# Expert rows gathered 128 at a time, and the next item's up projection moved ahead of the down projection

## The chip, the cores and the metric

The kernel runs on one core of a Trainium2 chip. The metric is the device time of one execution in microseconds (us), and the median of several runs is quoted. The trace is one further execution under the hardware profiler.

## What is computed

A block of an encoder on 512 tokens of width 1024, in float32: first a mixer (three gated branches, all fed by one input projection), then a mixture of experts, then a final RMSNorm. The mixture is what matters here. Each token picks one of 4 groups and then 2 of the 8 experts in it, so 1024 (token, expert) assignments fall on 32 experts:

```python
top_logit, top_idx = lax.top_k(exp_logits, TOP_K)           # TOP_K = 2
expert = g_idx[:, None] * EXPERTS_PER_GROUP + top_idx       # 32 experts
...
return (jax.nn.silu(xe @ w1[e]) * (xe @ w3[e])) @ w2[e]     # w1, w3: 1024x512, w2: 512x1024
...
y = jax.ops.segment_sum(yb * slot_w[:, None], slot_tok, num_segments=t + 1)[:t]
```

## The kernel before

The mixer takes the first half of the time and is not touched. Then the routing is worked out on VectorE with a few small products on TensorE, the normed tokens h2 are stored to the DRAM tensor hs, and the expert stage begins.

**Items.** Every expert's assignments are cut into items of at most 64 rows (SLOTS). An expert with up to 64 rows is one item, one with 65 to 128 rows is two, and one without rows is none. There is room for 48 items; the number in use is read from a table (tab) that the routing wrote, and the loops run over pairs of items. A pair shares one tile xg of 128 rows, its first item (s = 0) in partitions 0 to 63 and its second (s = 1) in 64 to 127.

**Row lookup.** Two one-hot tiles are built, is_q (which of the 64 rows of an item) and is_item (which item), and 8 products (L504) give for every row of every item the assignment that sits there. A row that no assignment takes gets a number past the last one. row_x holds the token to gather for each row, clipped to the last token where there is none; row_y holds where to store the result, past the end of the real rows of ys where there is none. After them VectorE works out the table (L1298 to L1311) and raises tab_ready, for which TensorE, ScalarE, GpSimd and SyncE wait.

**Rows in and out.** GpSimd gathers the rows of each item with an indirect DMA from hs (L880) after copying the item's indices to a small tile (L887), so two gathers for a pair. It stores each item's result with two indirect DMAs to ys (L904), one for each half of the columns, in pieces of 512 floats. Items with at most 32 rows (a table, less) move only 32 rows each time; all rows that move, move in full, empty ones too.

**Weights.** The weights of an expert are w13 (w1 and w3 together, 4 MB in two loads of 2 MB, L279) and w2 (one load of 2 MB, L282). There are three buffers for each (RING), expert e in buffer e % 3. SyncE issues the loads in order: first experts 0 to 2, then, in next_expert, for each later expert the first half of w13 when TensorE is half through the up projection of the buffer's last user (m13_half, L305), the second half when it is through (m13_done), and w2 when the down projection is done (y_ps, L310). SyncE waits in that order, so a load whose buffer is free still waits behind one whose buffer is not.

**The item loop on TensorE** (L555 to L573). For item n: up projection of 32 products into mm[s][0] (L524); for the second of a pair, the 8 transposes of the next pair's rows (rows_T, L518); a wait until ScalarE has taken the sigmoid (L764) and VectorE has made two multiplications (L1346, L1348); two transposes of the activated tile (L569); a wait for ScalarE's copy of them (L766); the down projection of 16 products into mm[s][1] (L533). ScalarE then copies the result out (L771) and GpSimd stores it. When all is stored, SyncE loads ys back (got, L324), VectorE adds the two rows of every token, and the final norm follows.

Of the kernel before, what the change touches and what calls it, by code (L numbers as in the profile page):

```python
# [21 lines left out]
I32 = mybir.dt.int32  # L22
# [18 lines left out]
RUN = ITEMS + 4  # L41
RING = 3
# [24 lines left out]
def build(nc, xT, stream, params, wsT, bs, wr, rbias, gfin, w13, w2, consts, out):  # L67
    with ExitStack() as ctx:
# [109 lines left out]
        filled = small_tile("filled", [P, RUN])  # L178
        past = small_tile("past", [P, RUN])
        row_y = small_tile("row_y", [P, RUN, 2], U32)  # L180
        row_x = small_tile("row_x", [P, RUN], U32)
        reach = small_tile("reach", [P, E])
        lessf = small_tile("lessf", [P, RUN])
        less = small_tile("less", [P, RUN], I32)
        item_rows = [small_tile(f"item_rows{s}", [SLOTS, 2], U32) for s in range(2)]
        next_rows = [small_tile(f"next_rows{s}", [SLOTS, 1], U32) for s in range(2)]
# [6 lines left out]
        is_q = at("is_q", [P, 2 * TT, SLOTS], F32, R9)  # L193
        is_item = at("is_item", [P, 2 * TT, RUN], F32, R9 + 4 * KB)
# [14 lines left out]
        ys = nc.dram_tensor("ys", [2 * T + RUN * SLOTS, D], F32, kind="Internal").ap()  # L209
# [3 lines left out]
        def bank(name, shape):  # L213
# [22 lines left out]
            value_scaled""".split()  # L236
# [14 lines left out]
        def _(sp):  # L251
# [46 lines left out]
            def next_expert(i, b):  # L298
# [9 lines left out]
                load13(e, b, 1)  # L308
                sp.wait_ge(w2_ld[b], 16 * i)
                sp.wait_ge(S["y_ps"], done)  # L310
                load2(e, b)

            sp.wait_ge(S["tab_ready"], 1)
            with sp.Fori(1, E // RING) as i:
# [17 lines left out]
        def _(pe):  # L332
# [177 lines left out]
            pairs = pe.value_load(tab[0:1, T_N:T_N + 1], min_val=PAIRS_MIN, max_val=ITEMS // 2)  # L510
# [10 lines left out]
            def up(s, w):  # L521
                for k in range(K):
# [29 lines left out]
            pe.wait_ge(S["xg_ld"], 32)  # L552
            rows_T()
            with pe.Fori(0, pairs) as i:
                for s in range(2):  # L555
                    n = 2 * i + s
                    turn = pe.value_load(tab[0:1, ds(n + T_TURN, 1)], min_val=16, max_val=16 * TURNS)
                    turn13 = pe.snap(turn * 2)
                    buf = pe.value_load(tab[0:1, ds(n + T_BUF, 1)], min_val=0, max_val=RING - 1)

                    pe.wait_ge(S["xgT_ready"], i + 1)
                    by_buffer(buf, turn13, w13_ld, up, s)
                    if s == 1:

                        pe.wait_ge(S["xg_ld"], i * 32 + 64)
                        rows_T()
                    pe.wait_ge(S["eact_ready"], n + 1)
                    for c in range(2):
                        last = nc.tensor.transpose(st[s][:, c * P:(c + 1) * P], eact[s][:, c * P:(c + 1) * P], ident)  # L569
                    last.then_inc(S["eactT_ps"], 1)  # L570
                    pe.wait_ge(S["eactT_ready"], n + 1)
                    by_buffer(buf, turn, w2_ld, down, s)
# [3 lines left out]
        def _(act):  # L576
# [183 lines left out]
            pairs = act.value_load(tab[0:1, T_N:T_N + 1], min_val=PAIRS_MIN, max_val=ITEMS // 2)  # L760

            def item(s, n, stored):
                act.wait_ge(S["m13_done"], n + 2)
                A(esig[s][:, :], mm[s][0][:, 0:FF // 2], ACT.Sigmoid).then_inc(S["esig_ready"], 1)  # L764
                act.wait_ge(S["eactT_ps"], n + 1)
                A(eactT[s][:, :, :].rearrange("p a b -> p (a b)"), st[s][:, 0:2 * P], ACT.Copy).then_inc(S["eactT_ready"], 1)  # L766

# [5 lines left out]
            for s in range(2):  # L773
                item(s, s, None)
            with act.Fori(1, pairs) as i:
                for s in range(2):
                    item(s, 2 * i + s, 32 * i)
# [9 lines left out]
        def _(pool):  # L787
# [88 lines left out]
            def half_empty(n):  # L876
                return pool.value_load(less[0:1, ds(n, 1)], min_val=0, max_val=1) == 1

            def fetch_rows(s, rows):
                nc.gpsimd.indirect_dma_start(  # L880
                    xg[s * SLOTS:s * SLOTS + rows, :], None, hs[:, :],
                    bass.IndirectOffsetOnAxis(ap=next_rows[s][0:rows, :], axis=0),
                    bounds_check=T - 1).then_inc(S["xg_ld"], 16)

            def rows_of(n, s):

                nc.gpsimd.tensor_copy(next_rows[s][:, :], row_x[0:SLOTS, ds(n, 1)]).then_inc(S["x_rows"], 1)  # L887
                pool.wait_ge(S["x_rows"], n + 1)
                pool.sem_inc(S["x_fetch"], 1)

            def fetch_pair(i):

                short = [half_empty(2 * i + s) for s in range(2)]
                pool.wait_ge(S["xgT_ps"], i)
                for s in range(2):
                    rows_of(2 * i + s, s)
                    with pool.If(short[s]):
                        fetch_rows(s, SLOTS // 2)
                    with pool.Else():
                        fetch_rows(s, SLOTS)  # L900

            def store_rows(s, rows):
                for j in range(2):
                    nc.gpsimd.indirect_dma_start(  # L904
                        ys_halves, bass.IndirectOffsetOnAxis(ap=item_rows[s][0:rows, j:j + 1], axis=0),
                        ey[s][j * SLOTS:j * SLOTS + rows, :], None,
                        bounds_check=2 * (2 * T + RUN * SLOTS) - 1).then_inc(y_st[s], 16)

            def store(n, s):

                short = half_empty(n)
                pool.wait_ge(S["y_copied"], n + 1)
                nc.gpsimd.tensor_copy(item_rows[s][:, :], row_y[0:SLOTS, ds(n, 1), :].rearrange("p a j -> p (a j)"))\  # L913
                    .then_inc(S["y_rows"], 1)
                pool.wait_ge(S["y_rows"], n + 1)
                pool.sem_inc(S["y_store"], 1)
                with pool.If(short):
                    store_rows(s, SLOTS // 2)
                with pool.Else():
                    store_rows(s, SLOTS)  # L920

            pool.wait_ge(S["rows_stored"], 16 * TT)
# [4 lines left out]
            for n in range(4):  # L927
# [514 lines left out]
```

## Time and profile before

| | us |
|---|---|
| median of 3 runs | 1227.3 (1226.41 to 1228.67) |
| the profiled execution, its own time | 1224.88 |
| its span, first to last instruction | 1223.1 |
| TensorE busy / VectorE / ScalarE / GpSimd | 1093.1 / 457.6 / 286.8 / 462.0 |
| mean granted TensorE clock | 0.956 of 2.4 GHz |

The busy times are sums over the whole span; which engine or queue ends a stage has to be read from that stage. The expert stage runs from about 690 us of the span to about 1193 us.

### The profile page before, as it was taken

To read this page: it belongs to the slowest core of one execution; us is meant where nothing else is said; L and a number is where in the kernel's file an instruction comes from. 1 tells how busy PE (TensorE), PEld (TensorE's weight loads), DVE (VectorE), ACT (ScalarE), POOL (GpSimd) and SP (SyncE) were. 2 spreads that over 40 slices of the span, in tenths; PEclk is the share of its full clock that TensorE was granted. 3 is DMA by queue.
4 is the path that set the end of the run, shared out by engine and by line. 5 is a ranking of instruction groups with operands and counts; after the bars stand their busy time and mean duration, and the time that the engine had idled before them with its cause. 6 is when DMAs were issued, how large, how long until landed. Compare 5 with 4: busy or idle time off the path is not lost.

```text
span 1223.1 us, 14611 instructions
## 1 busy us (share of the span) xinstructions
PE 1093.1 (89%) x4844; PEld 683.3 (56%) x4845; DVE 457.6 (37%) x705; ACT 286.8 (23%) x362; POOL 462.0 (38%) x460
## 2 busy tenths in 40 slices
PE   7999999999999999999996488888888888888780
PEld 4888888888788888888874233333332333333220
DVE  5999997644465055411214600011000100010005
ACT  5322332223454244322323001011101110010002
POOL 4544566556783455444430222222222222222120
PEclk8999999999999999999998699999999999999895
DMA  6222222222232232232297499999999999999975
GB/s 222 77 96 104 103 103 83 89 103 103 88 118 70 103 143 97 103 106 76 102 392 284 155 389 409 394 401 400 408 391 389 402 409 409 405 412 413 408 283 213
DMA packets 31752, 289.20 MB, mean 236 GB/s; under 512 B 4704, under 2 KB 4848, under 8 KB 12400
## 3 DMA queue, kind: packets, MB, share of 16 engines
q1 hardware_dynamic: 25856, 271.03, 56.5%
q0 software_dynamic: 5872, 17.85, 4.0%
q8 instruction: 14, 0.23, 0.1%
q14 instruction: 10, 0.08, 0.0%
HBM read 278.25 MB, written 10.62 MB: 236 GB/s over the span
## 4 chain that ended last, share of the span: by engine, by line
PE 79%; DVE 6%; DMA 5%; issue 4%; POOL 3%; ACT 3%; SPq 0%; POOLq 0%; DVEq 0%; ACTq 0%
PE mm L524 19%; PE mm L339 15%; PE mm L338 15%; PE mm L340 14%; PE mm L533 11%; DMA ew<-in_w 3%; POOL w_lo L794 2%; PE st L569 1%; DVE eup L1346 1%; DVE eact L1348 1%; ACT esig L764 1%; ACT eactT L766 1%; POOL sqv_sum L836 1%; DMA xt<-in_xT 1%; PE st L456 1%
## 5 line engine op out<-in xcount | busy, mean ns | idle before, releaser
L794 POOL TENSOR_TENSOR w_lo<-w_raw,w_hi 128x512 fp32r<-128x512 f32 x216 | 281.7, 1336 | 241.6 <-ACT w_hi L584 241.6
L524 PE MATMUL mm<-ew,xgT 128*64 128x512 f32 x1152 | 258.9, 602 | 5.7 <-DMA ew<-in_w 3.9
L338 PE MATMUL mm<-h_hi,w_hi 128*128 128x512 f32 x576 | 225.4, 391 | 0.0
L339 PE MATMUL mm<-h_lo,w_hi 128*128 128x512 f32 x576 | 224.3, 389 | 0.0
L340 PE MATMUL mm<-h_hi,w_lo 128*128 128x512 f32 x576 | 224.3, 389 | 0.0
L524 PEld LDWEIGHTS mm<-ew,xgT 128*64 128x64 f32 x1152 | 86.0, 139 | 172.4 <-issue 166.4
L1346 DVE TENSOR_TENSOR eup<-mm,esig 128x256 f32<-128x256 f32 x36 | 15.3, 425 | 440.2 <-ACT esig L764 440.2
L533 PE MATMUL mm<-ew,eactT 128*64 128x512 f32 x576 | 149.4, 666 | 28.6 <-ACT eactT L766 28.6
L1035 DVE SCALAR_TENSOR_TENSOR tr<-zb_pad,par,tr 128x512 f32<-128x512 f32 x232 | 154.8, 746 | 0.0
L584 ACT ACTIVATE w_hi<-w_raw 128x2048 fp32r<-128x2048 f32 x54 | 103.2, 1912 | 115.6 <-PE mm L340 109.2
L338 PEld LDWEIGHTS mm<-h_hi,w_hi 128*128 128x128 f32 x576 | 108.1, 188 | 23.4 <-issue 0.7
L339 PEld LDWEIGHTS mm<-h_lo,w_hi 128*128 128x128 f32 x576 | 108.1, 188 | 23.2 <-issue 0.7
L340 PEld LDWEIGHTS mm<-h_hi,w_lo 128*128 128x128 f32 x576 | 108.1, 188 | 22.7
L533 PEld LDWEIGHTS mm<-ew,eactT 128*64 128x64 f32 x576 | 43.8, 152 | 111.1 <-issue 111.1
L913 POOL COPY item_rows<-row_y 64x2 uint32 x36 | 6.5, 181 | 227.3 <-ACT ey L771 227.3
L904 POOL DMA_INDIRECT ys<-ey,item_rows x72 | 65.2, 906 | 46.8 <-issue 25.8
L764 ACT ACTIVATE esig<-mm 128x256 f32<-128x256 f32 x36 | 13.8, 384 | 254.4 <-PE mm L524 254.4
L771 ACT ACTIVATE ey<-mm 128x512 f32<-128x512 f32 x36 | 21.5, 597 | 166.5 <-PE mm L533 166.5
L880 POOL DMA_INDIRECT xg<-hs,next_rows x40 | 39.4, 985 | 39.4 <-POOL next_rows L887 25.6
L569 PE MATMUL st<-cst,eact 128*128 128x128 f32 x72 | 15.8, 301 | 31.9 <-DVE eact L1348 31.9
L1161 DVE TENSOR_TENSOR sig<-mm,sig 128x512 f32<-128x512 f32 x16 | 11.1, 692 | 87.0 <-PE mm L340 87.0
L887 POOL COPY next_rows<-row_x 64x1 uint32 (+1 forms) x40 | 8.9, 223 | 90.0 <-PE tr L518 82.6
(261 smaller groups left out, 1186.5 us busy)
## 6 DMA issues: line engine op xcount, KB each, us to landing
ew<-in_w SPq DMA_DIRECT2D x96, 2048.0 KB, 24.9
w_raw<-in_stream SPq DMA_DIRECT2D x54, 1024.0 KB, 4.8
got<-ys SPq DMA_DIRECT2D x8, 512.0 KB, 6.8
w_raw<-in_stream SPq DMA_DIRECT2D x4, 512.0 KB, 8.8
xt<-in_xT SPq DMA_DIRECT2D x4, 512.0 KB, 8.6
x1T<-in_xT POOLq DMA_DIRECT2D x1, 2048.0 KB, 10.4
hs<-h SPq DMA_DIRECT2D x4, 512.0 KB, 5.4
out_dram<-x_tok SPq DMA_DIRECT2D x4, 512.0 KB, 2.6
```

The lines of the kernel that those rows point to most:

```text
L338: nc.tensor.matmul(acc[:, :], w_hi[s][:, j, k, :], hi[:, k, :], start=(k == 0), stop=False)
L339: nc.tensor.matmul(acc[:, :], w_hi[s][:, j, k, :], lo[:, k, :], start=False, stop=False)
L340: last = nc.tensor.matmul(acc[:, :], w_lo[s][:, j, k, :], hi[:, k, :], start=False, stop=(k == K - 1))
L524: last = nc.tensor.matmul(mm[s][0][j * SLOTS:(j + 1) * SLOTS, :], xgT[:, k, s * SLOTS:(s + 1) * SLOTS], ew13[w][:, k, j, :], start=(k == 0 ...
L533: last = nc.tensor.matmul(mm[s][1][j * SLOTS:(j + 1) * SLOTS, :], eactT[s][:, c % 2, (c // 2) * SLOTS:(c // 2 + 1) * SLOTS], ew2[w][:, c, ...
L569: last = nc.tensor.transpose(st[s][:, c * P:(c + 1) * P], eact[s][:, c * P:(c + 1) * P], ident)
L584: A(w_hi[s][:, :, :, :], w_raw[s][:, :, :, :], ACT.Copy).then_inc(S["w_hi_ready"], 1)
L794: last = TTo(w_lo[s][:, :, at_k, :], w_raw[s][:, :, at_k, :], w_hi[s][:, :, at_k, :].bitcast(F32), ALU.subtract)
L880: nc.gpsimd.indirect_dma_start(xg[s * SLOTS:s * SLOTS + rows, :], None, hs[:, :], bass.IndirectOffsetOnAxis(ap=next_rows[s][0:rows, :], ax ...
L904: nc.gpsimd.indirect_dma_start(ys_halves, bass.IndirectOffsetOnAxis(ap=item_rows[s][0:rows, j:j + 1], axis=0), ey[s][j * SLOTS:j * SLOTS + ...
L1035: STT(conv_acc[s], z, w, conv_acc[s], ALU.mult, ALU.add).then_inc(S["tap_done"], 1)
L1346: TTo(eup[s][:, :], mm[s][0][:, 0:FF // 2], esig[s][:, :], ALU.mult).then_inc(S["eup_ready"], 1)
```

## The change

The two items of a pair are now laid out as 128 rows from the start: is_q has 128 columns, is_item has one column for each of the 26 pairs (RUNS) instead of one for each of the 52 items. One set of 8 products gives the rows to gather for both items of a pair; a second set of 32 products lays the same numbers out for the stores, each item's 64 rows once for each half of the columns. A pair is gathered by one indirect DMA of 128 rows, an item stored by one indirect DMA of 128 pieces. Rows without an assignment have an index past the bound, and the DMA passes over them (oob_is_err=False); the table less and the short forms are gone. xg is cleared once ahead.

On TensorE the up projection of the next item comes ahead of the down projection of this one, and the two transposes of this item's activated tile stand in the middle of the next item's up projection. ScalarE's order follows. On SyncE the w2 of an expert is loaded behind the w13 of the next one.

```diff
-        is_q = at("is_q", [P, 2 * TT, SLOTS], F32, R9)
-        is_item = at("is_item", [P, 2 * TT, RUN], F32, R9 + 4 * KB)
+        is_q = at("is_q", [P, 2 * TT, P], F32, R9)
+        is_item = at("is_item", [P, 2 * TT, RUNS], F32, R9 + 4 * KB)
...
+            def next2(i, b):
...
+                sp.wait_ge(w2_ld[b], 16 * i)
+                sp.wait_ge(S["y_ps"], done)
+                load2(e, b)
...
+            next13(1, 0)
             with sp.Fori(1, E // RING) as i:
-                for b in range(RING):
-                    next_expert(i, b)
-            for b in range(E % RING):
-                next_expert(E // RING, b)
+                next13(i, 1)
+                next2(i, 0)
+                next13(i, 2)
+                next2(i, 1)
+                next13(i + 1, 0)
+                next2(i, 2)
+            next13(E // RING, 1)
+            for b in range(2):
+                next2(E // RING, b)
...
             for a in range(2 * TT):
-                last = nc.tensor.matmul(st[1][0:SLOTS, 0:RUN], is_q[:, a, :], is_item[:, a, :],
+                last = nc.tensor.matmul(st[1][:, 0:RUNS], is_q[:, a, :], is_item[:, a, :],
                                         start=(a == 0), stop=(a == 2 * TT - 1))
             last.then_inc(S["rows_ps"], 1)
+            for s in range(2):
+                at_s = slice(s * SLOTS, (s + 1) * SLOTS)
+                for a in range(2 * TT):
+                    for j in range(2):
+                        last = nc.tensor.matmul(mm[1][1][j * SLOTS:(j + 1) * SLOTS, s * RUNS:(s + 1) * RUNS],
+                                                is_q[:, a, at_s], is_item[:, a, :],
+                                                start=(a == 0), stop=(a == 2 * TT - 1))
+            last.then_inc(S["rows_ps"], 1)
...
                     if k == K // 2 - 1:
                         last.then_inc(S["m13_half"], 1)
+                        if before is not None:
+                            act_T(1 - s, before)
...
+            pe.wait_ge(S["xg_ld"], 16)
             rows_T()
...
+            pe.wait_ge(S["xgT_ready"], 1)
+            up_item(0, 0, None)
...
+            with pe.Fori(0, last_pair) as i:
+                up_item(2 * i + 1, 1, 2 * i)
+                pe.wait_ge(S["xg_ld"], i * 16 + 32)
+                rows_T()
+                down_item(2 * i, 0)
+                pe.wait_ge(S["xgT_ready"], i + 2)
+                up_item(2 * i + 2, 0, 2 * i + 1)
+                down_item(2 * i + 1, 1)
+            n = pe.snap(last_pair * 2)
+            up_item(n + 1, 1, n)
...
+            rows_T()
+            down_item(n, 0)
+            act_T(1, n + 1)
+            down_item(n + 1, 1)
...
+                nc.gpsimd.indirect_dma_start(
+                    xg[:, :], None, hs[:, :], bass.IndirectOffsetOnAxis(ap=rows, axis=0),
+                    bounds_check=T - 1, oob_is_err=False).then_inc(S["xg_ld"], 16)
...
+                nc.gpsimd.indirect_dma_start(
+                    ys_halves, bass.IndirectOffsetOnAxis(ap=item_rows[s][:, :], axis=0), ey[s][:, :], None,
+                    bounds_check=4 * T - 1, oob_is_err=False).then_inc(y_st[s], 16)
...
+            fetch_rows(row_x[:, 0:1])
+            pool.wait_ge(S["xgT_ps"], 1)
+            fetch_rows(row_x[:, 1:2])
...
             with pool.Fori(0, pairs) as i:
-                store(2 * i, 0)
                 fetch_pair(i + 2)
-                store(2 * i + 1, 1)
+                store(i, 0)
+                store(i, 1)
...
+            dve.wait_ge(S["rows_ps"], 2)
+            step(STT(row_y[:, :, :].rearrange("p s i -> p (s i)"), mm[1][1][:, 0:2 * RUNS], 2.0,
+                     half_of[:, :, :].rearrange("p s i -> p (s i)"), ALU.mult, ALU.add))
             step(V.tensor_reduce(itemf[:, :], owner, AX.X, ALU.add))
```

Smaller edits go with these: three constant tiles (to_128, slot_of, half_of) are written on VectorE ahead of the routing by six instructions in place of one, the table gets one more entry (the last pair), the step that clipped row_x and the six that made less are gone, and GpSimd gathers the first two pairs straight from row_x without the copies.

## Rows read from the trace of the kernel before

**Rows 1.** The page: DMA share and rate in 40 slices.
```profile
DMA  6222222222232232232297499999999999999975
GB/s 222 77 96 104 103 103 83 89 103 103 88 118 70 103 143 97 103 106 76 102 392 284 155 389 409 394 401 400 408 391 389 402 409 409 405 412 413 408 283 213
```

**Rows 2.** Stretches: us, busy by engine (x instructions), clock granted to TensorE, DMA share, GB/s.
```profile
730.00:745.00 15.00, 14.03 (x62) 4.90 (x62) 2.04 (x4) 1.36 (x3) 2.75 (x5) 0.89 1.01 428
...
697.70:1183.50 485.80, 422.61 (x1890) 147.61 (x1888) 50.05 (x104) 47.79 (x105) 109.70 (x173) 0.95 1.00 401
678.00:697.70 19.70, 9.77 (x42) 4.84 (x42) 13.27 (x30) 0.00 (x0) 6.05 (x8) 0.54 0.18 58
1183.50:1192.70 9.20, 7.90 (x40) 2.89 (x36) 2.04 (x4) 0.77 (x2) 2.33 (x4) 1.00 0.13 39
```

**Rows 3.** DMA issues of the weights: count, KB each, median us to landing.
```profile
ew<-in_w SPq DMA_DIRECT2D x96, 2048.0 KB, 24.9
```

**Rows 4.** Waits of TensorE: us in total, times, longest us.
```profile
PE st L569 <- DVE eact L1348: 31.9, 36, 1.4
...
PE mm L533 <- ACT eactT L766: 28.6, 36, 1.0
...
PE mm L524 <- DMA ew<-in_w: 3.9, 2, 3.5
```

**Rows 5.** The chain that ended last: start us, us, what.
```profile
1137.90 41.26 DMA ew<-in_w
1179.20 7.11 PE mm L524 x32
1188.97 3.67 PE mm L533 x16
...
1195.87 2.26 DMA ys<-ey,item_rows
```

**Rows 6.** The weight load issued at 930.81 us, from issue to landing.
```profile
DMA to landing us min/median/max: 9.2/9.2/9.2
```

**Rows 7.** Timeline, 677 to 692 us, lookup to first product: start us, us, instructions [idle before].
```profile
677.54 1.95 PE L504 MATMUL st<-is_item,is_q 128*64 128x52 f32 x16 [7.01 <-DVEq L1283]
...
680.29 0.18 DVE L1293 TENSOR_SCALAR row_x<-past 64x52 uint32<-64x52 f32 x1
...
680.62 0.42 DVE L1297 TENSOR_SCALAR row_y<-filled 64x52 uint32<-64x52 f32 x2
...
683.85 1.01 POOL L880 DMA_INDIRECT xg<-hs,next_rows  x1 [0.86 <-POOL next_rows L887]
...
685.87 0.19 DVE L1311 TENSOR_SCALAR tab<-buff 128x48 int32<-128x48 f32 x1
...
687.55 1.97 PE L518 MATMUL tr<-cst,xg 128*128 128x128 f32 x8 [8.07 <-DMA xg<-hs,next_rows]
...
691.38 1.12 PE L524 MATMUL mm<-ew,xgT 128*64 128x512 f32 x2 [1.86 <-DVE xgT L1326]
```

**Rows 8.** Timeline, 1109 to 1131 us: TensorE's work in one pair.
```profile
1112.75 5.29 PE L533 MATMUL mm<-ew,eactT 128*64 128x512 f32 x16 [0.98 <-ACT eactT L766]
...
1117.87 7.03 PE L524 MATMUL mm<-ew,xgT 128*64 128x512 f32 x32
...
1124.84 1.09 PE L518 MATMUL tr<-cst,xg 128*128 128x128 f32 x8
...
1127.34 3.65 PE L533 MATMUL mm<-ew,eactT 128*64 128x512 f32 x16 [0.59 <-ACT eactT L766]
```

**Rows 9.** Stretches with the last two gathers alone, and the last store alone.
```profile
1189.00:1194.00 5.00, 3.62 (x16) 1.08 (x16) 0.00 (x0) 0.60 (x1) 1.92 (x4) 1.00 0.14 52
1195.80:1198.40 2.60, 0.00 (x0) 0.00 (x0) 0.00 (x0) 0.00 (x0) 0.90 (x1) 0.92 0.21 50
```

**Rows 10.** Groups, 690 to 1200 us: count, busy us, mean ns, idle before by releaser.
```profile
L904 POOL DMA_INDIRECT ys<-ey,item_rows x72 | 65.2, 906 | 46.8 <-issue 25.8 <-POOL item_rows L913 21.1
...
L880 POOL DMA_INDIRECT xg<-hs,next_rows x38 | 37.3, 983 | 37.5 <-POOL next_rows L887 23.8 <-issue 13.8
```

More of the change, by code:

```diff
@@ L41 @@
 RUN = ITEMS + 4
+RUNS = RUN // 2
 RING = 3
@@ L177, in build @@
         value = small_tile("value", [P, 2, TT])
[L178 to L186, printed above, removed]
+        filled = small_tile("filled", [P, RUNS])
+        past = small_tile("past", [P, RUNS])
+        row_y = small_tile("row_y", [P, 2, RUNS], U32)
+        row_x = small_tile("row_x", [P, RUNS], U32)
+        item_rows = [small_tile(f"item_rows{s}", [P, 1], U32) for s in range(2)]
+        next_rows = small_tile("next_rows", [P, 1], U32)
+        to_128 = small_tile("to_128", [P, P])
+        slot_of = small_tile("slot_of", [P, RUNS])
+        half_of = small_tile("half_of", [P, 2, RUNS])
         itemf = small_tile("itemf", [P, ITEMS])
@@ L519, in rows_T, with act_T, up @@
                 last.then_inc(S["xgT_ps"], 1)
-            def up(s, w):
+            def act_T(s, n):
+                pe.wait_ge(S["eact_ready"], n + 1)
+                for c in range(2):
+                    last = nc.tensor.transpose(st[s][:, c * P:(c + 1) * P], eact[s][:, c * P:(c + 1) * P], ident)
+                last.then_inc(S["eactT_ps"], 1)
+            def up(s, w, before):
                 for k in range(K):
@@ L550, in by_buffer, with up_item @@
                         products(s, 2)
-            pe.wait_ge(S["xg_ld"], 32)
-            rows_T()
[L554 to L572, printed above, removed]
+            def up_item(n, s, before):
+                turn = pe.value_load(tab[0:1, ds(n + T_TURN, 1)], min_val=16, max_val=16 * TURNS)
+                turn13 = pe.snap(turn * 2)
+                buf = pe.value_load(tab[0:1, ds(n + T_BUF, 1)], min_val=0, max_val=RING - 1)
+                by_buffer(buf, turn13, w13_ld, lambda s, w: up(s, w, before), s)
@@ L771, in item @@
                 A(ey[s][:, :], mm[s][1][:, :], ACT.Copy).then_inc(S["y_copied"], 1)
-            for s in range(2):
-                item(s, s, None)
-            with act.Fori(1, pairs) as i:
-                for s in range(2):
-                    item(s, 2 * i + s, 32 * i)
+            up_sigmoid(0, 0)
+            for n in range(2):
+                copy_T(n, n)
+                up_sigmoid(n + 1, 1 - n)
+                copy_y(n, n, None)
+            last_pair = act.value_load(tab[0:1, T_N + 1:T_N + 2], min_val=PAIRS_MIN - 1, max_val=ITEMS // 2 - 1)
+            with act.Fori(1, last_pair) as i:
+                for s in range(2):
+                    copy_T(2 * i + s, s)
+                    up_sigmoid(2 * i + (s + 1), 1 - s)
+                    copy_y(2 * i + s, s, 16 * i)
+            n = act.snap(last_pair * 2)
+            stored = act.snap(last_pair * 16)
+            copy_T(n, 0)
+            up_sigmoid(n + 1, 1)
+            copy_y(n, 0, stored)
+            copy_T(n + 1, 1)
+            copy_y(n + 1, 1, stored)
             for t in range(TT):
@@ L902, in store_rows @@
[L902 to L911, printed above, removed]
+                    xg[:, :], None, hs[:, :], bass.IndirectOffsetOnAxis(ap=rows, axis=0),
```

109 lines of the change are left out of this document (47 added, 62 removed).

## The prediction

> **What bounds the kernel now.** I read the page's slices first. In the mixer the DMA engines move about 100 GB/s; from the routing's end to near the end of the span their share stands at 90% or more and they move 390 to 413 GB/s [rows 1]. So the expert stage has to be read by its transfers as well as by TensorE. The stretches give the size: in the 485.8 us from 697.7 us, when the first weight load of the loop is issued, to 1183.5 us, when the stream ends, the share is 1.00 and the rate 401 GB/s; in the 19.7 us before it is 0.18, and in the 9.2 us after it 0.13 [rows 2]. 15 us in which nothing but weights moves run at 428 GB/s [rows 2].
>
> TensorE looks just as full: the chain of waits names it for most of the stage. But its waits sum to 31.9 us for VectorE's activation, 28.6 us for ScalarE's copy, and only 3.9 us for weights [rows 4]. The two views agree when the queue is looked at. The chain's last link before the end is a weight load that took 41.26 us from issue to landing [rows 5], where 2.10 MB at 428 GB/s is 4.9 us of work: by then it stands behind some 36 us of other loads, and the median load took 24.9 us [rows 3]. TensorE releases a buffer about as fast as the stream fills one, the queue never runs dry after 698 us, and near the end TensorE has caught up with it. So what sets the end is when the stream starts, how many bytes it has to move at what rate, and what follows its end. TensorE's 60 us of waits are slack, except in so far as they feed the queue.
>
> **The change, part by part.**
>
> *Up ahead of down, w2 behind w13.* This removes the two waits inside an item, up to 60 us of TensorE's time [rows 4]. A pair then needs two ups of 7.03, two downs of 3.65, 1.09 for the row transposes [rows 8], two times about 0.3 for the two transposes of the activated tile (a quarter of those 8) and some 2 us of gaps: 25 us, 18 pairs 450 us. The stream needs more, below, so I cost this at nothing; its cover is the stream, and without it it would be worth some 30 to 60 us. What it triggers is earlier releases, hence a longer queue, not a higher rate. The cost to look for is a dry queue: at an expert with two items SyncE waits for the second item's up, and now the w2 ahead of it waits too. The thinnest place is the load issued at 930.81 us, which landed after 9.2 us, 4.3 us more than its own work [rows 6]. One w2 less in the queue there is 4.9 us; faster items repay it (12.5 us in place of 13.7, the stage's 495 us over 36 items, so some 20 us ahead after the 233 us to that point). Bounds 0 and 5 us; I take 0.
>
> *The tail.* w13 of the last expert now has two loads of w2 behind it, 9.8 us. After its landing come an up of 7.03, row transposes 1.09, a down 3.65, two transposes and their copy with about 1.4, a down 3.65 and some 2 of gaps: 18.8 us, so 9.0 us after the stream. Before, the last up started at 1179.20 and the last down ended at 1192.64 [rows 5], 9.1 us after the stream's end. Bounds: 2 us lost if TensorE is at half clock there (a down then took 5.29 in place of 3.65 [rows 8]), 5 us won if rows and gaps hide; I take 0.5 won. The last item's store is one issue instead of two, 0.9 us and a gap of about 0.3 each [rows 10]: 1.2 won.
>
> *The start.* This lies bare, since the stream waits for the first up. The lookup was 16 instructions in 1.95 us [rows 7], at a clock of 0.54, mostly the lower level of 1.2 GHz [rows 2]. The new first set has 128 columns in place of 64: between 1.95 us and the 16 times 0.246 us of the transposes that load 128 columns (8 in 1.97 [rows 7]), 3.9 us; I take 3.2. The second set, 64 instructions of the old width, costs 64 times 0.122 = 7.8 us, half of it if the clock rises; I take 5.8. The gather doesn't suffer: it loses a copy and its wait and is one issue, against a second issue at 683.85 [rows 7]. But VectorE waits for the second set before row_y, and the whole table stands behind that in its order: 5.4 us from 680.62 to tab_ready at 686.06 [rows 7]. So tab_ready moves to 677.6 + 3.2 + 5.8 + 0.2 + 5.4 = 692.2, and the row transposes from 687.55 [rows 7], where they waited for the gather, to about 692.4: 4.9 us late. The register loads of the first up now stand behind its wait (0.5 to 1 more), and a clock still up from the lookup gives back up to 2.9. Constants (+0.5) and shorter lookup steps on VectorE (-0.3) cancel. I take 4.5, bounds 2 and 7.5. Two w13 in a row then close the hole of some 2.4 us that the queue had up to 715 us: 0.7 won.
>
> *The rows.* The loop's 87 weight loads are 182.4 MB; the stretch moved 401 GB/s times 485.8 us = 194.8 MB [rows 2], so gathers and stores were 12.4 MB, half each. The 1024 assignments at 4 KB, in and out, are 8.4 MB, some 8.2 in the stretch: 4.2 MB, a third, is empty rows. What a byte costs has three readings. At the mean rate 4.2 MB is 10.5 us. By engine time: the last store alone took 0.21 of 16 engines for 2.6 us at 50 GB/s, 67 engine-us per MB, and the last gathers 0.14 for 5 us at 52 GB/s, 43 [rows 9]; so 6.2 MB of each cost (67 + 43) x 6.2 / 16 = 42.6 us, and a third less is 14.4. By what is left over: 485.8 less 182.4 MB at 428 GB/s (426) less the 2.4 us hole is 57 us, a third of it 19.4. I take 14.4, nearest to the operation itself. No row shows a DMA that passes over rows. If an empty row costs as much as a full one (36 stores of 128 pieces and 18 gathers of 128 rows, half as much again as before), the stage loses 22 us instead, by the same rates: the other bound.
>
> Sum: 4.5 - 0.7 - 0.5 - 1.2 - 14.4 = -12.3 us. Against the profiled execution's 1224.9 us that gives 1212.6; the median of the runs stands 2.4 above it, so the forecast is 1215.
>
> How a shorter DMA is spread over the engines is not in the rows, which show their mean share alone. The Trainium skill, in DMA: Bandwidth & Descriptors, "The descriptor swizzle", has a transfer to 128 partitions put partitions 0 to 3 and 32 to 35 on the first engine, and so on by fours. By that rule the saving would be about 0 and the sum +2, 1229: the first rival below. No run here has shown it for an indirect DMA.
>
> **Rivals.**
>
> *The rows that are left sit on few engines.* Rows of an item fill its slots from 0 up, and every weight load needs all engines. Suppose each engine serves fixed slots, four low ones and four from 32 up. Some 1514 stored rows in 36 items mean about 13 items over 32 rows. The first engine then gets 36 x 4 + 13 x 4 = 196 pieces a half: 196 stores of 2 KB at 0.137 us and 98 gathers of 4 KB at 0.175 us (rates of [rows 9]) are 44 us, against 42.6 now. Nothing is saved, sum +2: 1229, or 1226 if the start costs least. For it: equal full rows today, uneven after. Against it: nothing in the rows. It decides from the point where the fullest engine has as much as today's mean.
>
> *Slower: eight neighbouring slots to an engine.* The same place, but the first engine gets up to 8 rows of every item: 288 x 0.137 + 144 x 0.175 = 64.7 us, 22 more than now; some items have fewer than 8 rows, so 12 to 20. It decides where an engine holds more than about five of an item's low rows. Sum +14 to +22: 1241 to 1249.
>
> *Empty rows cost as before,* the change not doing what it says: 2 + 22, 1251. For it nothing, the bytes in the queue's row would tell.
>
> *The queue runs dry* while SyncE waits at an expert with two items: 36 items on 32 experts make about four such places, and one to four times 5 us on top of the forecast is 1220 to 1235. For it the 9.2 us of [rows 6], against it the share near 1.00 through the whole stretch [rows 2].
>
> **How the numbers follow.** A difference below 0.2% (2.5 us) can't be told from no change. Forecast, saving spread over the engines, wholly or with a part lost (8 to 14 us): 0.50, 1205 to 1222. Fixed slots by fours: 0.25, of it 0.06 faster, 0.12 same, 0.07 slower. Eights: 0.11. Empty rows: 0.05. Dry queue: 0.09, of it 0.03 faster, 0.02 same. Faster 0.59, same 0.14, slower 0.27. The forecast's own range is 1205 (saving 19.4, start 2) to 1222; the range over the cases, 1204 to 1237, leaves out the eights and the empty rows.
>
> **What would show it.** Right: the software queue's bytes down by about 5.5 MB, a share near 1.00 from the first issue to the stream's end with a higher rate, TensorE waiting for weights (tens of us) instead of for activations, tab_ready near 692 us and the first up near 696. Uneven engines: bytes down, but a mean share well under 1.00 while TensorE waits for weights. Wrong as a whole: a share under 1.00 while TensorE doesn't wait, for then the queue and not the stream sets the end.

## The result and the profile after

The changed kernel takes 1199.0 us (median of 4 runs, 1196.7 to 1199.5) against 1227.0 for the kernel before beside it: a ratio of 0.9766, 95% interval 0.9749 to 0.9783, so 28 us faster. The forecast was a gain of 12 us, with 1204 us as the low end of the range. The profiled execution took 1196.7 us, with a span of 1194.8 against 1223.1.

The page of the changed kernel, DMA share and rate in 40 slices and the software queue's row (packets, MB, share of 16 engines), answers to [rows 1]:

```profile
DMA  6122222222223132223256749999999999999955
GB/s 227 71 106 107 75 100 106 106 81 95 106 105 106 71 141 105 105 80 105 105 211 290 294 200 425 425 427 425 429 427 426 425 429 426 428 427 427 428 213 215
...
q0 software_dynamic: 6448, 12.36, 2.8%
```

The software queue, which carries the gathers and stores, moved 17.85 MB before and moves 12.36 now: the 5.5 MB that were forecast. But the slices of the expert stage, which read 389 to 413 before, now stand at 425 to 429 throughout. The stream has fewer bytes to move, and it also moves each of them faster.

The stretches of the changed kernel, with the columns of [rows 2]; the last five are its tail in steps of 5 us:

```profile
730.00:745.00 15.00, 14.99 (x74) 5.16 (x72) 2.04 (x4) 1.75 (x4) 3.43 (x5) 1.00 1.01 427
701.80:1158.20 456.40, 417.19 (x1902) 140.14 (x1900) 51.97 (x108) 47.58 (x105) 61.64 (x104) 0.97 0.99 417
678.00:701.80 23.80, 14.58 (x106) 10.31 (x108) 9.27 (x23) 0.00 (x0) 2.08 (x2) 0.54 0.08 25
1158.20:1165.40 7.20, 6.18 (x30) 1.74 (x24) 0.09 (x1) 0.87 (x2) 2.05 (x3) 1.00 0.07 25
...
1135.00:1140.00 5.00, 5.00 (x20) 1.46 (x18) 0.00 (x0) 0.38 (x1) 0.00 (x0) 0.83 1.02 427
1140.00:1145.00 5.00, 5.00 (x26) 1.72 (x24) 0.85 (x2) 0.38 (x1) 0.00 (x0) 1.00 0.88 377
1145.00:1150.00 5.00, 2.71 (x14) 0.72 (x12) 0.00 (x0) 0.60 (x1) 1.16 (x2) 1.00 0.59 249
1150.00:1155.00 5.00, 5.00 (x26) 1.60 (x24) 0.00 (x0) 0.38 (x1) 0.00 (x0) 1.00 0.34 143
1155.00:1160.00 5.00, 5.00 (x28) 1.92 (x24) 2.04 (x4) 0.38 (x1) 1.24 (x2) 1.00 0.13 49
```

The two spans differ by 28.3 us, and the stretches tell where. The stream starts at 701.77 us (the timeline below) in place of 697.69: +4.1. It lasts 456.4 us to its last transfer in place of 485.8 [rows 2]: -29.4. From there to the end of the last down, 7.2 us in place of 9.1: -1.9. The last store is issued 1.9 us after it in place of 3.2: -1.3. The rest is 0.2.

The 29.4 us divide by rates. The 194.8 MB of the old stretch at 427 GB/s, as in the first row here, would have taken 456.2 us, 29.6 less. The new stretch moved 417 x 456.4 = 190.3 MB: 4.5 MB less is another 10.5 us at that rate. That would be 445.7 us, and 10.7 of it came back, 8.6 of them in the tail (225 GB/s over the last 18.2 us): the share falls from 1.02 to 0.13 over 17 us, as it would if some of the 16 engines finish early and others late. e4 below tests that.

The waits of TensorE in the changed kernel (us in total, times, longest us) answer to [rows 4]:

```profile
PE mm L555 <- DMA ew<-in_w: 38.4, 13, 5.5
```

The two activation waits of 31.9 and 28.6 us are gone, the one for weights has grown from 3.9 to 38.4 us. The chain of waits at its end (start us, us, what), to be set beside [rows 5]:

```profile
1111.83 36.27 DMA ew<-in_w
1148.14 3.65 PE mm L555 x16
...
1156.78 3.61 PE mm L566 x16
1161.71 3.67 PE mm L566 x16
...
1167.28 2.37 DMA ys<-ey,item_rows
```

A weight load sets the last up, and the end follows within 20 us of it: the stream still sets the end.

The start in the timeline of the changed kernel, as in [rows 7]:

```profile
677.97 3.61 PE L519 MATMUL st<-is_item,is_q 128*128 128x26 f32 x16 [6.67 <-DVEq L1332]
...
681.51 3.62 PE L526 MATMUL mm<-is_item,is_q 128*64 128x26 f32 x64
...
685.18 0.21 DVE L1344 SCALAR_TENSOR_TENSOR row_y<-mm,half_of 128x52 uint32<-128x52 f32 x1 [2.87 <-PE mm L526]
...
690.40 0.19 DVE L1360 TENSOR_SCALAR tab<-buff 128x48 int32<-128x48 f32 x1
...
691.10 1.94 PE L540 MATMUL tr<-cst,xg 128*128 128x128 f32 x8 [5.97 <-DVEq L1361]
...
696.29 12.25 PE L555 MATMUL mm<-ew,xgT 128*64 128x512 f32 x48 [3.25 <-issue]
...
701.77 11.25 SPq L280 DMA_DIRECT2D ew<-in_w  x4
```

VectorE waits for the second lookup set before row_y, the table stands behind that, and the transposes of the first rows wait for the table, not for their gather any more.

### The profile page after: what moved, and what is told of

Same layout as the page of the kernel before. It is cut to its first block, busy times and chain, and to the rows that moved or that the text cites. A ratio compares the mean times of both kernels' runs of the same rounds, so it can differ in the third digit from the quotient of the medians.

```text
span 1194.8 us, 14559 instructions
## 1 busy us (share of the span) xinstructions
PE 1090.6 (91%) x4908; PEld 679.9 (57%) x4909; DVE 453.7 (38%) x703; ACT 286.8 (24%) x362; POOL 409.0 (34%) x382
## 3 DMA queue, kind: packets, MB, share of 16 engines
q0 software_dynamic: 6448, 12.36, 2.8%
## 4 chain that ended last, share of the span: by engine, by line
PE 72%; DMA 16%; DVE 4%; POOL 3%; issue 3%; ACT 0%; SPq 0%; POOLq 0%; DVEq 0%; ACTq 0%
PE mm L555 16%; DMA ew<-in_w 15%; PE mm L354 15%; PE mm L355 15%; PE mm L353 15%; PE mm L566 6%; POOL w_lo L860 2%; PE tr L540 1%; POOL sqv_sum L902 1%; PE st L547 1%; DMA xt<-in_xT 1%; PE st L471 1%; DVE x_tok L1398 1%; DMA got<-ys 1%; DVE hp_lo L1010 1%
## 5 line engine op out<-in xcount | busy, mean ns | idle before, releaser
L555 PE MATMUL mm<-ew,xgT 128*64 128x512 f32 x1152 | 275.6, 623 | 42.5 <-DMA ew<-in_w 38.4
L555 PEld LDWEIGHTS mm<-ew,xgT 128*64 128x64 f32 x1152 | 81.3, 142 | 208.8 <-issue 159.0
L566 PE MATMUL mm<-ew,eactT 128*64 128x512 f32 x576 | 130.7, 595 | 1.0 <-ACT eactT L817 1.0
L566 PEld LDWEIGHTS mm<-ew,eactT 128*64 128x64 f32 x576 | 39.8, 137 | 75.5 <-issue 75.2
L961 POOL COPY item_rows<-row_y 128x1 uint32 x36 | 6.5, 181 | 211.0 <-ACT ey L824 211.0
L952 POOL COPY next_rows<-row_x 128x1 uint32 x18 | 3.3, 184 | 148.5 <-PE tr L540 148.5
L817 ACT ACTIVATE eactT<-st 128x256 f32<-128x256 f32 x36 | 13.8, 384 | 166.4 <-PE st L547 166.4
L964 POOL DMA_INDIRECT ys<-ey,item_rows x36 | 36.1, 1002 | 33.2 <-POOL item_rows L961 32.0
L540 PEld LDWEIGHTS tr<-cst,xg 128*128 128x128 f32 x152 | 17.0, 145 | 20.7 <-issue 20.7
```

The source lines that it names most:

```text
L540: last = nc.tensor.transpose(tr[k // 4][:, k % 4, :], xg[:, k * P:(k + 1) * P], ident)
L555: last = nc.tensor.matmul(mm[s][0][j * SLOTS:(j + 1) * SLOTS, :], xgT[:, k, s * SLOTS:(s + 1) * SLOTS], ew13[w][:, k, j, :], start=(k == 0 ...
L566: last = nc.tensor.matmul(mm[s][1][j * SLOTS:(j + 1) * SLOTS, :], eactT[s][:, c % 2, (c // 2) * SLOTS:(c // 2 + 1) * SLOTS], ew2[w][:, c, ...
L964: nc.gpsimd.indirect_dma_start(ys_halves, bass.IndirectOffsetOnAxis(ap=item_rows[s][:, :], axis=0), ey[s][:, :], None, bounds_check=4 * T ...
```

## The experiments

Behind the result stood a question that the prediction had not asked: why did the old stream run at 401 GB/s while its share was 1.00? Finer stretches of the kernel before show it (same columns):

```profile
735.00:740.00 5.00, 5.00 (x26) 1.72 (x24) 0.00 (x0) 0.60 (x1) 1.95 (x3) 1.00 1.02 433
...
745.00:750.00 5.00, 5.00 (x26) 1.78 (x24) 0.00 (x0) 0.60 (x1) 1.68 (x4) 1.00 1.02 388
750.00:755.00 5.00, 5.00 (x24) 1.51 (x20) 0.00 (x0) 0.00 (x0) 1.81 (x2) 1.00 0.99 346
```

The first stretch has stores in it (issued at 737.19 and 738.38) and runs at 433. The other two follow the gathers issued at 744.38 and 746.50 us: the engines are as busy as ever and move 9 and 19% less than 427. So the theories had to be about gathers: what they read, how many bytes, how many rows in one DMA, or over which partitions it is laid out. A good measure is the rate from 715 to 1115 us, inside the stream: 402 GB/s in the kernel before (first line), 427 in the changed one (second):

```profile
715.00:1115.00 400.00, 349.39 (x1570) 122.84 (x1572) 42.72 (x89) 39.98 (x88) 93.08 (x147) 0.96 1.01 402
...
715.00:1115.00 400.00, 368.76 (x1680) 123.46 (x1676) 44.27 (x93) 42.33 (x93) 56.06 (x93) 0.97 1.01 427
```

**What is read, and how many bytes**

*e1: the kernel before, with each empty slot's gather reading a row of its own in place of the last token's.*

```
-  step(TS(row_x[part, :], past[part, :], float(T - 1), None, ALU.min))
+  step(STT(empty[part, :], past[part, :], float(T), cap[part, :], ALU.is_ge, ALU.mult))
+  step(TTo(row_x[part, :], past[part, :], empty[part, :], ALU.subtract))
```

> The kernel before, in which alone the empty rows of a gather read 64 different tokens' rows (eight times the slot's number) instead of all reading the last token's row; they carry no result. Bytes, packets and order stay. Theory 1 (one row that everything reads): the dips of the stream after each pair of gathers go, the rate of the expert stage rises from 401 to about 425 GB/s, and the kernel takes about 1200 us, some 27 less than before. Theory 2 (what counts is how many rows move): the rate stays near 401 and the time within 2 us of before.

Measured: 1227.5 us, ratio 1.0003 (0.9990 to 1.0017), 400 GB/s. That many empty slots read one row is not the cause.

*e2 and e3: the changed kernel, with gathers that move all 128 rows; empty slots read the last token (e2) or each its own row (e3).*

```
-  step(TTo(row_x[:, :], past[:, :], filled[:, :], ALU.add))
+  step(TTo(past[:, :], past[:, :], filled[:, :], ALU.add))
+  step(TS(row_x[:, :], past[:, :], float(T - 1), None, ALU.min))
```

> The changed kernel, in which the gathers move all 128 rows again and every empty row reads the last token's row; the stores still pass over empty rows. Some 1280 rows or 5.2 MB more in the gathers, 12 us at 427 GB/s, of which a more even load of the engines may give back some. Theory 1 (one row that everything reads): the dips come back, the rate falls to about 400 GB/s and the time is 1222 to 1235 us. Theory 2 (rows moved): the rate stays near 425 and the time is 1205 to 1211 us.

> As the kernel with full gathers, but each empty row reads a token of its own (four times its slot's number), so the same bytes from other addresses. Theory 1 (one row that everything reads): no dips, the rate near 425 GB/s, 1203 to 1211 us, at least 12 less than with the one row. Theory 2 (rows moved): the same time as with the one row.

Measured: e2 1207.3 us, 0.9847 (0.9824 to 0.9869); e3 1206.8 us, 0.9846 (0.9823 to 0.9869). The software queue moved 18.64 MB in both, 6.3 more than in the changed kernel, and the rate stayed there:

```profile
715.00:1115.00 400.00, 367.33 (x1664) 122.72 (x1662) 43.40 (x90) 41.95 (x92) 55.83 (x93) 0.97 1.01 426
```

So 6.3 MB cost 8 us; 14.7 at 427 GB/s, less what full, equally loaded engines save in the tail. These bytes don't slow the stream; they only lengthen it. With more bytes in the software queue than before (18.64 against 17.85 MB) the kernel is still 20 us faster.

*e12: the changed kernel, with stores that write all 128 pieces of every item (ys made larger for the empty ones).*

```
-  ys = nc.dram_tensor("ys", [2 * T, D], F32, kind="Internal").ap()
+  ys = nc.dram_tensor("ys", [2 * T + RUN * SLOTS, D], F32, kind="Internal").ap()
...
-  bounds_check=4 * T - 1
+  bounds_check=2 * (2 * T + RUN * SLOTS) - 1
```

> The changed kernel with stores that write all 128 pieces of an item, empty rows to places of their own behind the real rows of ys; the gathers still pass over empty rows. 2560 pieces of 2 KB or 5.2 MB more, 12 us at 427 GB/s, of which the even load of the engines in the stores may give some back: 1203 to 1211 us, with the rate of the stream unchanged near 426. If stores of empty rows cost more than their bytes: over 1213 us and a lower rate.

Measured: 1205.5 us, 0.9825 (0.9810 to 0.9840), 17.59 MB, 428 GB/s: 5.2 MB more for 6.6 us, the same price as a gather's bytes.

**The form of the gather**

*e5: the changed kernel, with a pair's rows fetched by two gathers of 64, one into each half of the partitions, as before; empty rows are still passed over.*

```
-  nc.gpsimd.indirect_dma_start(xg[:, :], None, hs[:, :],
-      bass.IndirectOffsetOnAxis(ap=rows, axis=0), bounds_check=T - 1, oob_is_err=False)
+  for s in range(2):
+      nc.gpsimd.indirect_dma_start(xg[s * SLOTS:(s + 1) * SLOTS, :], None, hs[:, :],
+          bass.IndirectOffsetOnAxis(ap=half_rows[s][:, :], axis=0), bounds_check=T - 1, oob_is_err=False)
```

> The changed kernel with the pair's gather cut in two again: one of 64 rows into partitions 0 to 63, one of 64 rows into 64 to 127, the indices of each copied to partitions 0 to 63 as in the kernel before; empty rows are passed over, so bytes and rows are those of the changed kernel. Theory 3 (the form: a gather that lands in half of the partitions slows the weight stream beside it): the dips come back, the rate falls below 415 GB/s and the time is 1211 to 1221 us (24 us for 1504 rows before, so some 16 for 1024). Rival (rows moved alone): 1199 to 1202 us, rate near 426.

Measured: 1221.6 us, 0.9947 (0.9930 to 0.9963). The bytes are those of the changed kernel (12.36 MB), and 22.6 of its 28 us are gone. The dips are back; the last two rows follow gathers issued at 762.13 and 763.42 us:

```profile
715.00:1115.00 400.00, 359.21 (x1590) 118.63 (x1588) 42.23 (x88) 40.19 (x88) 69.20 (x118) 0.94 1.01 404
...
765.00:770.00 5.00, 5.00 (x26) 1.68 (x24) 0.00 (x0) 0.40 (x2) 1.21 (x2) 1.00 1.02 346
770.00:775.00 5.00, 5.00 (x26) 1.46 (x22) 0.85 (x2) 0.38 (x1) 0.00 (x0) 1.00 0.97 299
```

*e6: two gathers for a pair, each over all 128 slots and passing over the other item's half, the second behind the first.*

```
+  for s in range(2):
+      if s:
+          pool.wait_ge(S["xg_ld"], i * 32 + 16)
+      nc.gpsimd.indirect_dma_start(xg[:, :], None, hs[:, :],
+          bass.IndirectOffsetOnAxis(ap=both_rows[s][:, :], axis=0), bounds_check=T - 1, oob_is_err=False)
```

> The changed kernel with two gathers for a pair, each over all 128 slots, the first passing over the second item's slots and the second over the first's; the second starts when the first has landed. Rows and bytes as in the changed kernel. Theory 3 (the form, half of the partitions): no dips, rate near 426 GB/s, 1197 to 1203 us. Rival (two gathers instead of one): dips and time as with the two gathers of 64 rows.

Measured: 1201.6 us, 0.9787 (0.9770 to 0.9803), and no dips:

```profile
715.00:1115.00 400.00, 368.41 (x1675) 124.81 (x1676) 45.84 (x94) 42.26 (x93) 75.46 (x126) 0.97 1.01 425
```

The number of gathers costs next to nothing: 2.6 us more than the changed kernel, and TensorE waits 13.4 us for gathers here and not there. Each of these gathers, too, lands its rows in one half of the partitions, the first in 0 to 63 and the second in 64 to 127, so that alone does not slow the stream. But here only half as many rows are in flight at once, which left overlap as an explanation.

*e13: as e5, with the second gather of 64 waiting for the first.*

```
+  if s:
+      pool.wait_ge(S["xg_ld"], i * 32 + 16)
```

> As the kernel with two gathers of 64 rows into half of the partitions each, but the second gather starts only when the first has landed, as it does in the kernel with two gathers over 128 slots. If landing in half of the partitions is what slows the stream: the dips stay and the time is 1216 to 1226 us. If it is two gathers under way at once: no dips, rate near 425 GB/s, 1199 to 1204 us.

Measured: 1222.2 us, 0.9962 (0.9948 to 0.9976), 404 GB/s. Overlap of the two is not the cause. That left two: the form with 64 slots, or the half of the partitions over which these slots are laid out.

*e14 and e15: as e13, but both gathers land in partitions 32 to 95 (e14), or both in 0 to 63 (e15, the control).*

```
-  xg[s * SLOTS:(s + 1) * SLOTS, :], None, hs[:, :],
+  xg[32:96, :], None, hs[:, :],
```

In e15 the second line has xg[0:64, :].

> As the kernel with two gathers of 64 rows of which the second waits for the first, but both gathers land in partitions 32 to 95 of the tile, half in the lower and half in the upper 64 partitions; the first item's rows are overwritten, so that half of the up projections work on other rows, with the same instructions and bytes. Theory 1, it is where the rows land (one half of the partitions): no dips behind the gathers, 424 to 428 GB/s from 715 to 1115 us, 1198 to 1206 us. Theory 2, it is the form with 64 rows, wherever they land: dips stay, 402 to 408 GB/s, 1218 to 1226 us.

> The control: both gathers of 64 rows land in partitions 0 to 63; again the first item's rows are overwritten, and the upper half of the tile holds zeros. Theory 1, where the rows land: dips stay, 400 to 408 GB/s, 1218 to 1230 us (the fuller half may end later). Theory 2, the form: the same 402 to 408 GB/s and 1218 to 1226 us. If this one has no dips, writing both to one place hides them and the run on partitions 32 to 95 tells nothing.

Measured: e14 1203.7 us, 0.9815 (0.9796 to 0.9834); e15 1221.6 us, 0.9957 (0.9943 to 0.9972). The rate of e14:

```profile
715.00:1115.00 400.00, 368.32 (x1668) 123.00 (x1666) 44.25 (x92) 42.33 (x93) 71.64 (x123) 0.96 1.01 426
```

and of e15:

```profile
715.00:1115.00 400.00, 358.45 (x1616) 119.34 (x1614) 42.52 (x89) 40.90 (x90) 68.77 (x120) 0.95 1.01 408
```

The same gathers of 64 slots, moved by 32 partitions, cost 18 us less. So it counts over which partitions a gather is laid out: over one half of them (0 to 63 or 64 to 127) it slows the stream, over 32 to 95 or 0 to 127 it doesn't. The Trainium skill, in SBUF — State Buffer, "Door 1: The DMA port swizzle (why [64,N] ≈ [32,N])", has partitions 0 to 63 share eight of the sixteen ports by which DMAs write, and 64 to 127 the other eight. By that rule a gather laid out over 32 to 95 reaches all sixteen, and the two rates agree with it: 426 against 408 GB/s.

Where the moved rows land cannot be the cause by itself, though. In e6 each gather's rows land in one half, at 425 GB/s. And in e14 an item with at most 32 rows lands in partitions 32 to 63, all in the lower half, which is so for 23 of the 36 items by the routing of the reference's inputs. The seventh gather is one of them. It moves the same 28 rows (28 packets of 4 KB in both traces), into partitions 32 to 59 in e14 (first line, issued at 737.30 us) and 0 to 27 in e15 (second line, issued at 737.74):

```profile
741.00:746.00 5.00, 5.00 (x26) 1.59 (x24) 0.00 (x0) 0.38 (x1) 0.00 (x0) 1.00 1.03 433
...
741.00:746.00 5.00, 5.00 (x26) 1.58 (x23) 0.00 (x0) 0.38 (x1) 0.00 (x0) 1.00 1.01 361
```

What differs is the layout of the whole DMA, the slots that it passes over included. One explanation is that the layout sets which engine carries which slot; the traces do not name the engine of a packet, so this is not shown. In the dips the share stays near 1.00: the engines are held up, not idle.

*e7: the kernel before, with one gather of all 128 rows for a pair, in the old order and with the empty rows moved.*

```
-  fetch_rows(s, SLOTS // 2)
...
-  fetch_rows(s, SLOTS)
+  nc.gpsimd.indirect_dma_start(xg[:, :], None, hs[:, :],
+      bass.IndirectOffsetOnAxis(ap=pair_rows[:, :], axis=0), bounds_check=T - 1)
```

> The kernel before with the one thing that a pair is gathered by one DMA of 128 rows, empty rows read in full, in place of two of 64 or 32 rows; lookup, stores and order stay. It moves some 2560 rows in the gathers instead of 1824, 3 MB or 7 us more at 427 GB/s. Theory 3 (the form): the dips go, the rate rises to 420 or more and the time is 1205 to 1214 us. Rival (rows moved, or the stores): 1230 to 1240 us with the dips.

Measured: 1215.6 us, 0.9908 (0.9885 to 0.9930), a little above the range expected. The software queue moved 20.87 MB, 3 more than before, and the kernel is 11 us faster: the form of the gather alone, as the stores keep theirs. It stops there because TensorE has become the bound; its waits for activations stand (us, times, longest us), the one for weights is gone from the list and the queue begins to run dry (419 GB/s at a share of 0.99):

```profile
PE st L569 <- DVE eact L1334: 31.9, 36, 1.4
PE mm L533 <- ACT eactT L766: 28.7, 36, 1.0
```

**The order**

*e8: the kernel before with the new order alone* (up ahead of down on TensorE and ScalarE, w2 behind the next w13 on SyncE, fetch ahead of store on GpSimd).

```
+  next13(i, 1)
+  next2(i, 0)
...
+  up_item(2 * i + 1, 1, 2 * i)
...
+  down_item(2 * i, 0)
```

> The kernel before with the order alone changed: the next item's up projection ahead of the down projection on TensorE and ScalarE, w2 behind w13 of the next expert on SyncE, the next pair's gathers ahead of the stores on GpSimd. Rows, gathers and stores stay. If the weight stream alone sets the end: the same rate near 401 GB/s, TensorE waits for weights instead of for the activation, 1224 to 1230 us. If the order itself gives time: under 1220 us.

Measured: 1227.7 us, 1.0005 (0.9994 to 1.0016), 403 GB/s. TensorE's waits for activations went and came back as one for weights:

```profile
PE mm L546 <- DMA ew<-in_w: 55.9, 15, 7.3
```

Under the slow stream the order is worth nothing.

*e9: the changed kernel with the old order*, the reverse of that diff.

> The changed kernel's rows (one gather of 128, one store per item, empty rows passed over) in the old order on all queues: up, activation, down, and w2 behind its own w13. If the stream sets the end whatever the order: 1197 to 1203 us. If with the faster stream the old order's waits make TensorE the bound, as in the kernel before with gathers of 128, where it never waited for weights and the rate was 419: the share falls under 1.00, TensorE waits for activations and not for weights, 1214 to 1221 us.

Measured: 1218.3 us, 0.9933 (0.9917 to 0.9948). TensorE waits as it did before, and for no weights:

```profile
PE st L578 <- DVE eact L1333: 31.9, 36, 1.4
PE mm L542 <- ACT eactT L776: 28.7, 36, 1.1
```

and the stream has holes in it, a share of 0.97 inside the stage:

```profile
715.00:1115.00 400.00, 350.04 (x1580) 123.62 (x1576) 43.39 (x90) 39.99 (x89) 52.88 (x88) 0.96 0.97 410
```

So the same order is worth 0 beside the slow stream (e8) and 19 us beside the fast one (1218.3 to 1199.0).

**The uneven engines**

*e4: the changed kernel, with an item's rows dealt out over its slots*, so that each group of four neighbouring slots gets one before any gets a second.

```
-  consts[:, C_Q:C_Q + SLOTS] = np.arange(SLOTS)
+  c = np.arange(SLOTS)
+  rank = c // 4 % 8 + 8 * (c // 32) + 16 * (c % 4)
+  consts[:, C_Q:C_Q + SLOTS] = rank
...
-  2 * T + np.arange(RUN) * SLOTS + q
+  2 * T + np.arange(RUN) * SLOTS + rank[q]
```

> The changed kernel with the ranks of an item's rows dealt out over its 64 slots (rank 0 to slot 0, 1 to slot 4, 2 to slot 8, and so on) in place of filling them from slot 0 up; same rows, same bytes. If engines serve fixed groups of four slots and the left-over rows sit on few of them: the stream's share, which falls from 1.00 to 0 over some 17 us at the end, falls over less than 8 us, the stream ends about 8 us sooner, and the kernel takes about 1192 us, 5 to 8 less than the changed kernel. If the slow fall has another cause (the last loads' own landing): 1199 us, within 2 us of the changed kernel, with the same slow fall.

Measured: 1192.9 us, 0.9731 (0.9707 to 0.9754). The tail of e4, to be set beside that of the changed kernel above:

```profile
1135.00:1140.00 5.00, 3.49 (x18) 0.90 (x14) 0.85 (x2) 0.98 (x2) 0.18 (x1) 1.00 1.01 428
1140.00:1145.00 5.00, 2.56 (x6) 0.77 (x8) 0.00 (x0) 0.00 (x0) 0.98 (x1) 0.72 1.00 424
1145.00:1150.00 5.00, 5.00 (x24) 1.63 (x22) 0.00 (x0) 0.38 (x1) 0.00 (x0) 0.94 0.63 266
1150.00:1155.00 5.00, 5.00 (x28) 2.06 (x26) 2.04 (x4) 0.38 (x1) 1.24 (x2) 1.00 0.07 26
```

The share stays full 5 us longer and then drops within 8 us in place of 17. With rows in slots from 0 up, then, the engines are unevenly loaded, and evening that out is worth 6.1 us by the medians (the slowest run here is 2.6 us below the fastest of the changed kernel). The Trainium skill, in DMA: Bandwidth & Descriptors, "The descriptor swizzle", puts the partitions of a 128-partition transfer on the engines by fours. This tail agrees with that, as the dealing was made by it; but the same dealing would even out groups of eight as well, so the size of the groups is not shown.

**The start, and the best version**

*e10: the changed kernel, with row_y made behind the table*, so that VectorE doesn't hold the table back for the second lookup set.

```
-  dve.wait_ge(S["rows_ps"], 2)
-  step(STT(row_y[...], mm[1][1][:, 0:2 * RUNS], 2.0, half_of[...], ALU.mult, ALU.add))
...
   dve.sem_inc(S["tab_ready"], 1)
+  dve.wait_ge(S["rows_ps"], 2)
+  step(STT(row_y[...], mm[1][1][:, 0:2 * RUNS], 2.0, half_of[...], ALU.mult, ALU.add))
```

> The changed kernel with row_y worked out on VectorE after the table instead of ahead of it (GpSimd waits for it before the first store). tab_ready and with it the first up and the whole stream come some 3 us sooner (tab_ready near 687.5 instead of 690.6 us): 1195 to 1197 us if the stream's start counts in full; 1199 if it is made up for elsewhere.

Measured: 1195.6 us, 0.9745 (0.9729 to 0.9760): 3.4 us by the medians. The last table entry is written at 686.5 us in place of 690.4 and the first up starts at 692.3 in place of 696.3. So the trace shows a start 4 us earlier. The gain in the total fits that but is less certain, as the runs overlap (1193.5 to 1197.6 against 1196.7 to 1199.5).

*e11: e4 and e10 together.*

> Both of the two edits that go further than the changed kernel: ranks dealt out over the slots, and the table ahead of row_y. If they add up, 1188 to 1191 us (1192.9 less some 3); if the one hides the other, 1192 to 1193.

Measured: 1191.2 us, 0.9704 (0.9690 to 0.9718), 36 us faster than the kernel before and the fastest of all versions; its interval overlaps that of e4 alone, so that its last 1.7 us are not certain.

## Why the prediction was wrong, step by step

**What bounds the kernel: right, with a gap.** Stream start, stream length and what follows did account for the whole difference. But the 57 us "left over" beside the loads at 428 GB/s were used only as one of three readings of a price per byte. The 12.4 MB of gathers and stores at that rate are 29 of them. The other 28 were mostly the cost of the gathers' form (22.6 in e5; 29.6 by the rates above, which include the old stream's hole), and no byte count shows it. The "15 us in which nothing but weights moves" [rows 2] are a slip: they hold the stores issued at 737.19 and 738.38 us, at 428 GB/s all the same.

**The rows: this term failed.** 14.4 us were forecast and, with the hole of 0.7, 29.4 were measured. The bytes were right (5.5 MB), and so is "at the mean rate" as their price: 10.5 us. What failed is pricing "by engine time" with gathers that run alone [rows 9], where no weight stream is there to be slowed. Beside the weights, a gather laid out over one half of the partitions slows the whole stream (e5, e13 and e15 against e6 and e14). The step took "the gather" to change in bytes and in number of issues, and never asked what else the new form, one DMA over 128 partitions, changes. By rates that is 29.6 us, with the hole in it; undone alone, in e5, it costs 22.6.

**The order: "I cost this at nothing; its cover is the stream" failed in its second half.** In the kernel before it is true (e8). But the other part of the same change took that cover away, and then the order is worth 19 us (e9). The cover should have been tested against the forecast's own new stream. Without the order, e9 shows, the change would have come to 1218 us, nearer to the forecast of 1215, but that would have been luck: a stream sped up by a term that was not in the sum, held back by an order that was costed at nothing. "30 to 60 us" without the cover was too much, as TensorE in the old order is only those 19 us behind the faster stream.

**The tail and the last store: right in sign and size.** -1.9 against -0.5 forecast with bounds of -5 to +2, and -1.3 against -1.2.

**The start: right in sum, not in parts.** +4.1 against 4.5. The first lookup set took 3.61 us (3.2 taken), the second 3.62 (5.8 taken), so the table was ready at 690.6 us, not 692.2; the up then started 5.2 us after the transposes, against 3.8 before [rows 7].

**The queue:** it doesn't run dry; the share is 1.01 from 715 to 1115 us, and TensorE waits 38.4 us for weights. So the signs named for being right came, the higher rate among them. But the rate rose because of the gathers' form, which the prediction did not name, so the sign did not tell a right account from this one.

**Rivals.** *Fixed slots by fours* had 0.25 and a time of 1229. Its mechanism is there: the tail slopes over 17 us, and e4 wins 6.1 by making it steeper. Its result didn't come, because its 42.6 us of today's gathers and stores left out what the form costs. Forecast and rival shared the same wrong price. (Its 13 items over 32 rows are what the routing has; 1514 rows would make them 11.) *Eights* (1241 to 1249), *empty rows cost as before* (1251) and *queue dry* (1220 to 1235) did not occur: the time is far below the eights, the bytes rule out the empty rows, and the share rules out a dry queue. The range's low end is a slip too: a saving of 19.4 and a start of 2 make 1207.5, not 1205.

**What stays open.** Why the layout of a gather counts, as said at e14. And why half-partition gathers cost the stream about as much with the empty rows moved (402 GB/s before) as with them passed over (404 in e5). Gather by gather the loss does go with the rows that move: in e15 the stretch behind a gather that moves 64 rows (issued at 868.28 us) runs at 361 GB/s, and the one behind the next, whose item has a single row (issued at 879.06), at 426:

```profile
868.30:879.00 10.70, 9.61 (x46) 2.82 (x42) 0.75 (x3) 1.36 (x3) 0.96 (x1) 1.00 1.01 361
879.10:888.10 9.00, 8.62 (x40) 2.90 (x42) 0.15 (x1) 0.98 (x2) 3.31 (x5) 1.00 1.01 426
```

So fewer rows should have cost less in e5. In the kernel before, items with at most 32 rows go by gathers of 32, a third layout that no run here prices by itself.

## What to carry to other kernels

Price an indirect DMA beside the stream that it shares engines with, not alone, and look for stretches where the share is full and the rate is low: there something holds the engines up. Lay a gather out over both halves of the partitions, and deal its valid rows out over the slots. Where an edit is costed at nothing because something else is the bound, work out the bound again with the rest of the change in place: two parts that are worth 0 and 9 to 11 us alone (e8, e9 and e7) were worth 28 together.

## What the runs showed of the hardware

After two gathers laid out over one half of the partitions each, the 16 engines move between 299 and 388 GB/s in place of 427 for some 10 us while they stay fully busy (kernel before and e5). Gathers of 64 slots laid out over partitions 32 to 95 leave the stream at 426, even where all the rows that move land in the lower half. An indirect DMA doesn't move the rows whose index is out of bounds (17.85 to 12.36 MB). The rows that are left seem to keep the engines of their slots: the last transfers ended over 17 us, and over 8 us once the rows were dealt out.
